# Handing the second direction of a chunked state walk from ScalarE to VectorE, late in the walk

## The diff under test

A new function `walk_dve` gives VectorE the three small instructions of the second direction (`d = 1`) from step `second_walk(p)` on: from the eighth step (`c = 7`) in pairs 0 to 4, and from the first in the last pair. `walk_act` leaves them out from there and keeps the first direction. TensorE's program is the same, save that it waits for VectorE's count where it waited for ScalarE's. The call stands in `rwkv_dve` just ahead of `out_added_dve`, that is behind all that prepares the next pair.

```diff
+def second_walk(p):
+    return 7 if p + 1 < RT else 0
+
+
+def walk_dve(k, p):
+
+    v, d = k.nc.vector, 1
+    for c in range(second_walk(p), NK):
+        v.wait_ge(*k.when("rhs", p, d, c))
+        v.tensor_copy(k.PB[:, d, :], k.ps[:, chain_bank(d, c, "rhs"), 0:CK]).then_inc(*k.says(DVE, "rhs kept", p, d, c))
+        v.wait_ge(*k.when("solved", p, d, c))
+        v.tensor_copy(k.SC[:, NK * d + c, 0, :], k.ps[:, chain_bank(d, c, "solved"), 2 * CK:3 * CK]).then_inc(*k.says(DVE, "solved kept", p, d, c))
+        if c + 1 < NK:
+            v.wait_ge(*k.when("state mm", p, d, c + 1))
+            v.tensor_scalar(k.SC[:, NK * d + c, 2, :], k.ps[:, chain_bank(d, c, "state"), CK:2 * CK], k.EC[:, p % 2, d, c:c + 1], None, ALU.mult)\
+                .then_inc(*k.says(DVE, "state", p, d, c + 1))
 
 def walk_act(k, p):
 
     a = k.nc.scalar
     for c in range(NK):
-        for d in range(2):
+        ways = range(1 if c >= second_walk(p) else 2)
+        for d in ways:
             a.wait_ge(*k.when("rhs", p, d, c))
...
-        for d in range(2):
+        for d in ways:
             a.wait_ge(*k.when("solved", p, d, c))
...
-        for d in range(2):
+        for d in ways:
             if c + 1 < NK:
                 a.wait_ge(*k.when("state mm", p, d, c + 1))
...
             bonus_products_dve(k, p + 1)
+        walk_dve(k, p)
         out_added_dve(k, p)
```

## The computation

```python
def rwkv7_scan(r, w, k, v, kk, bb, s0, reverse):
    def step(s, inp):
        r_t, w_t, k_t, v_t, kk_t, b_t = inp
        sa = jnp.einsum('bhij,bhj->bhi', s, kk_t)
        s = s * w_t[:, :, None, :] - sa[..., None] * b_t[:, :, None, :] + v_t[..., None] * k_t[:, :, None, :]
        return s, jnp.einsum('bhij,bhj->bhi', s, r_t)
    ...

for d in range(2):
    tc = rwkv_dir_terms(...)
    tl = rwkv_dir_terms(...)
    s_ctx, yc = rwkv7_scan(*tc[:6], zeros, d == 1)
    _, yl = rwkv7_scan(*tl[:6], s_ctx, d == 1)
    oc = oc + yc + tc[6]
    ol = ol + yl + tl[6]
```

## Baseline

| what | value |
|---|---|
| median of 3 runs | 2414.02 us (2411.48 to 2417.76) |
| profiled execution, its own time | 2414.07 us |
| its span on the chip | 2412.8 us |
| PE busy | 2286.0 us, 95% of the span |
| DVE busy | 1730.8 us, 72% |
| ACT busy | 639.4 us, 27% |
| one step of the walk | 2.17 us (1425.61 to 1427.78 in pair 0) |
| a whole walk | some 26 to 27 us, six times |

### Its profile

The page is one execution under the profiler, slowest core; times in us unless marked ns, Lnnn a source line. Parts: engine busy times, 40 slices in busy tenths (PEclk is TensorE's granted clock), DMA queues, the critical chain, the costliest instruction groups (busy, mean ns, idle before and its releaser), DMA issues.

```text
span 2412.8 us, 40086 instructions
## 1 busy us (share of the span) xinstructions
PE 2286.0 (95%) x17186; PEld 1696.7 (70%) x17186; DVE 1730.8 (72%) x2924; ACT 639.4 (27%) x1323; POOL 235.7 (10%) x261
## 2 busy tenths in 40 slices
PE   7999989999997999999999999999999998999997
PEld 3586568888883788888855676766766654678873
DVE  3886487887798888878947869798797316765443
ACT  1314341111002311111033344544444403111111
POOL 2000000201541002024500000000000000000000
PEclk9999999999998999999999999999999998999999
DMA  8232435554432233343213101010010032121102
GB/s 340 79 114 98 144 110 174 172 173 165 172 127 70 88 131 128 134 149 129 98 63 120 38 20 38 5 37 22 21 36 3 20 120 87 63 70 61 36 18 105
DMA packets 42370, 227.95 MB, mean 94 GB/s; under 512 B 4753, under 2 KB 4881, under 8 KB 26065
## 3 DMA queue, kind: packets, MB, share of 16 engines
q1 hardware_dynamic: 21600, 140.56, 16.2%
q0 software_dynamic: 20016, 82.72, 10.0%
q10 hardware_dynamic: 576, 2.11, 0.2%
HBM read 219.07 MB, written 6.29 MB: 93 GB/s over the span
## 4 chain that ended last, share of the span: by engine, by line
PE 84%; DVE 11%; ACT 2%; issue 2%; DMA 1%; POOL 0%; ACTq 0%; DVEq 0%; POOLq 0%
PE ps L689 21%; PE ps L2346 10%; PE ps L911 7%; PE ps L3409 6%; PE ps L3598 3%; PE ps L2124 3%; PE ps L1045 3%; PE ps L461 2%; PE ps L1744 2%; PE ps L3793 2%; PE ps L2365 2%; PE ps L2356 2%; PE ps L1246 1%; PE ps L3070 1%; PE ps L3058 1%
## 5 line engine op out<-in xcount | busy, mean ns | idle before, releaser
L2346 PE MATMUL ps<-H,ring 128*128 128x256 f32 (+1 forms) x832 | 271.4, 487 | 5.4 <-ACT LW L2565 2.6
L689 PE MATMUL ps<-right_sums,left_sums 128*128 128x256 f32 x1056 | 242.8, 379 | 2.7 <-DVE left_sums L669 2.7
L2346 PEld LDWEIGHTS ps<-H,ring 128*128 128x128 f32 x832 | 157.4, 190 | 112.9 <-issue 92.8
L689 PEld LDWEIGHTS ps<-right_sums,left_sums 128*128 128x128 f32 x1056 | 200.5, 190 | 30.6 <-DVE left_sums L669 3.5
L689 PE MATMUL ps<-H,ring 128*128 128x256 f32 x704 | 164.6, 385 | 11.3 <-ACT H L632 11.3
L911 PE MATMUL ps<-G,ring 128*128 128x256 f32 x704 | 159.8, 379 | 0.0
L689 PEld LDWEIGHTS ps<-H,ring 128*128 128x128 f32 x704 | 134.9, 193 | 34.0 <-issue 11.5
L911 PEld LDWEIGHTS ps<-G,ring 128*128 128x128 f32 x704 | 133.8, 190 | 18.2
L381 POOL DMA_DIRECT2D ada_late<-ada_rest x104 | 55.9, 538 | 688.2 <-DVE mod L361 375.7
L756 ACT ACTIVATE C<-U,params_sb 128x512 f32<-128x512 f32 x44 | 35.8, 814 | 315.0 <-DVE U L781 315.0
L689 PE MATMUL ps<-H,left_sums 128*128 128x256 f32 x352 | 87.2, 389 | 0.0
(11 more groups left out here) (633 smaller groups left out, 4923.7 us busy)
## 6 DMA issues: line engine op xcount, KB each, us to landing
ada_late<-ada_rest POOLq DMA_DIRECT2D x104, 512.0 KB, 3.8
ring<-w_up SPq DMA_DIRECT2D x44, 1024.0 KB, 4.8
ring<-w_down SPq DMA_DIRECT2D x16, 1024.0 KB, 4.8
ring<-od_in SPq DMA_DIRECT2D x16, 1024.0 KB, 4.9
ring<-ev_in SPq DMA_DIRECT2D x15, 1024.0 KB, 4.8
ada_early<-ada_rest POOLq DMA_DIRECT2D x24, 512.0 KB, 5.1
ada_first_sb<-ada_first SPq DMA_DIRECT2D x7, 1024.0 KB, 16.4
ring<-ab_in SPq DMA_DIRECT2D x7, 1024.0 KB, 6.9
```

The costliest lines, as they stand in the source:

```text
L689: return pe.matmul(product(k, n, j), lhsT[:, i, :], rhs[:, i, :], start=(i == 0), stop=(i == 3))
L2346: mm = pe.matmul(k.ps[:, bank + b, 0:tn], wv[:, kk, (i % 2) * P:(i % 2 + 1) * P], k.H[:, kk, t0:t0 + tn], start=(kk == 0), stop=(kk == DT ...
```

## A guess before measuring

TensorE's fixed-order list was taken to bound the kernel. 2414.07 plus 9.6 for the late start, 3.3 for the clock and 0 for the links gave 2427.0 us, 0.54% slower, range 2419.5 to 2431.5.

## Timing with the edit

The kernel needs nearly the same time, 0.48% more.

The changed kernel takes 2424.46 us (median of 5 runs, 2421.09 to 2429.53), the kernel before 2413.0 in the same comparison (2408.35 to 2417.76). The ratio is 1.0048, with a 95% interval from 1.0034 to 1.0062: slower by 11.6 us, between 8.2 and 15.0. 2427.0 was predicted, 2.5 us too much. The execution profiled after the change took 2421.09 us itself, the fastest of its five. Three executions, one of the kernel before and two of `e5_both_by_dve`, ran in a slower state (2799 to 3010 us, mean granted clock 0.75 to 0.81) and are left out of every median and ratio.

A forecast was written before the change was run, and what follows sets the result against it.

The forecast's parts named there:

- What bounds the walk: In the six walks: TensorE's fixed-order list bounds the kernel, and a microsecond of the walk is one of the kernel.
- The links taken over: Copies and scalings moved to VectorE: equal to ScalarE's within 0.03 us, so 0 us in the sum.
- The loss at the far end: Slower VectorE copies of `rhs` and `solved` would cost 0.12 us a step, 4.4 us in all.
- The second direction's lag is hidden behind the first's products: In each step of a walk, the first direction does not wait for the second's links; size 0.
- the first direction's `rhs` waits for the second's values product: In TensorE's list between scaling and next `rhs`: it starts 0.15 us after the first direction's scaling ended.
- The place in the list: Eighth step of pairs 1 to 4: VectorE, behind bonus product L2740, copies 2.4 us late each; 9.6 us.
- The clock: TensorE's clock falls to half after three of the four stalls, 1.1 us each: 3.3 us, ends 0 and 6.8.
- The stall alone: Rival: pairs 1 to 4 stall but TensorE's clock stays; 2423.7 us, chance 0.22.
- The shorter step: Rival: 31 scalings by VectorE each gain the step 0.10 us, clock does not fall; 2420.6 us, chance 0.12.
- the faster case: Rival: ScalarE's second instruction holds TensorE's next product, so steps fall by 0.47 us; 2406.3 us, chance 0.04.
- the slow copies: Rival: VectorE reads PSUM slower than thought, 4.4 us on top of both terms; 2431.4 us, chance 0.10.

The follow-up runs named there:

- e5_both_by_dve: Kernel before, with VectorE taking both directions' links in the last pair alone, ScalarE all others: 2410.8 us, ratio 1.0.
- e2: The change, but in pairs 1 to 4 VectorE takes over only from the tenth step (c = 9): 2410.34 us, ratio 0.9994.
- e11: The order of e9, with VectorE making the second direction's links where it has time, as in e2: 2417.29 us, ratio 1.0008.
- e1: The change cut to the last pair: VectorE takes the second direction there, ScalarE keeps pairs 0 to 4: 2414.86 us, ratio 1.0009.
- e6: VectorE takes the second direction in the last pair alone, with one extra scratch copy ahead of its copy of `rhs`: 2412.9 us, ratio 1.0007.
- e7: Kernel before, with the second direction's next values product moved ahead of its output products in TensorE's list: 2409.8 us, ratio 0.9993.
- e8: e7 plus the wait for the second direction's values product moved ahead of the first's last output product: 2411.56 us, ratio 0.9988.
- e9: Kernel before, with the second direction's identity product of the kept state moved behind the first's state product: 2413.67 us, ratio 1.0002.
- e3: The change, but in pairs 1 to 4 VectorE takes over from the sixth step (c = 5): 2445.88 us, ratio 1.0143.
- e4b: The change, with TensorE working on four idle products of 256 columns in the stall of pairs 1 to 4: 2420.71 us, ratio 1.0034.

## Review

### Why the prediction was right, point by point

- **What bounds the walk.** Right in that a microsecond of a walk is one of the kernel: the steps' 11.0 us stand beside 11.6 of the ratio (though the two profiled executions are only 7.0 apart, by what happened outside the walks). Right in that ScalarE is not the bound: e2, e5 and e11 change the engine and not the step.
- **The links taken over, 0 us.** Right. The copies take 0.224 and 0.225 us and the scaling 0.283, where 0.22 and 0.28 were estimated from the rows of 128 columns; the step is 2.18 against 2.17, 0.01 x 37 = 0.4 us. The loss at the far end (0.12 us a step, 4.4 us) is excluded by the steps of e1 and by e2's interval. The Trainium skill says in "VectorE: DVE Perf Modes", Specifications, that ScalarE sits closer to PSUM. Here the copy takes 0.224 us on VectorE against 0.21 on ScalarE, and the scaling goes the other way, 0.283 against 0.31.
- **"The second direction's lag is hidden behind the first's products".** This step of the argument was wrong, without weight in the sum. e6 shows 0.02 us of slack at the second direction's copy, so that a step of both directions closes through it. That the first direction's `rhs` waits for the second's values product does not set the step by itself either: e7 and e8 moved the product and its wait, and the step stayed at 2.17; only with e9's order did it fall. The zero of the sum fits the rows, in which TensorE starts the two `rhs` groups 0.14 us apart and ScalarE its two copies 0.13, so that VectorE could not start the second much earlier. It was reached by a reason that does not hold for the copy, and is in part luck: VectorE's copy only had to be slower or later by more than 0.02 us for the step to grow.
- **The place in the list, 9.6 us.** Right in place and size: 2.4 us a pair predicted, 2.4 to 2.6 measured in pairs 2 to 4, 1.7 in pair 1, 9.3 in all (8.9 against the same steps of the kernel before). VectorE was not late in pair 0 (0.54 us idle ahead of its first copy) nor in the last. e2 and e3 move the number of the step and the loss goes and comes with it.
- **The clock, 3.3 us.** The mechanism was right and the term too large: in the one execution profiled it fell behind two of the four stalls and not three, and cost 0.95 and 0.81 us each and not 1.1, 1.8 in all. e4b takes it away and leaves the stall. The number of stalls was a guess between two rows, and how often the clock falls in other executions is not known.
- **The 2.5 us by which the forecast was high.** 1.1 of them lie in its base: 2414.07, where the median of the kernel before is now 2413.0. As a difference 12.9 was predicted, and the medians differ by 11.5 (11.6 by the ratio). The 1.4 between them are of the size of the clock term's 1.5, which comes from one execution.
- **The rivals.** The stall alone (2423.7) and the forecast (2427.0) both lie within the runs' spread, and the median is nearer to the stall alone; as differences 9.6 and 12.9 both lie within the interval of 8.2 to 15.0. Timing does not decide between them. The profile does, for something between: the clock fell, but less often. The shorter step, the faster case and the slow copies fall with e1 and e2.

### What to carry to other kernels

An engine that is idle for half of a stretch is not free at the moment that counts: look for the start of its last instruction ahead of the new work, and compare it with the start of what the new work replaces. When a chain has two lanes that share one in-order list, an instruction that is off one lane can be on the other's path; moving one obstacle out may only expose the next, so try the moves together before dropping them. And when a stall is put into a chain of small products, count the clock as well as the wait.

### What the runs showed of the hardware

- VectorE's copy of 128x64 from PSUM takes 0.224 us against 0.21 on ScalarE, and the scaling by a per-partition value 0.283 against 0.31. Two copies in a row start 0.15 us apart on VectorE (1891.90 and 1892.05) and 0.13 on ScalarE.
- In the change's profiled execution, gaps of 2.17 and 2.23 us (pairs 2 and 4) between products of 64 columns were followed by the half clock, and gaps of 2.22 and 1.46 us (pairs 3 and 1) were not. In e4b, where some 2 us of products stood in each gap, none of the four was. In the longer stall of e3, 6.58 us in pair 1, the clock was at 0.50 while TensorE still stood.
- Half clock costs such a chain 0.95 us in a step of 2.18 that lies almost wholly in it (3.12, pair 2), some 44%, and 0.81 where the clock was back for the step's last 0.4 us (pair 4). ScalarE's three instructions in pair 2's step kept their 0.21, 0.21 and 0.31 us.
- TensorE can stand in such a chain without a wait that the profile names: 0.51 us in pair 1 of the change, 0.48 in pair 0 of the kernel before.
